# Recurrent levels on one signed distance: one exponential for each level, keys and queries of a level in one array

**Profiler page.** One profiled execution on the slowest core, in us unless ns is written; L12 is line 12 of the kernel. 1 busy time (PEld: TensorE's weight loads), 2 busy tenths in 40 slices (PEclk: granted clock), 3 DMA queues, 4 the chain that ended last, 5 costly groups with the idle time before them and its releaser, 6 DMA issues.

```text
span 2598.7 us, 27920 instructions
## 1 busy us (share of the span) xinstructions
PE 2095.1 (81%) x9856; PEld 1206.3 (46%) x9856; DVE 1134.2 (44%) x2204; ACT 378.6 (15%) x788; POOL 783.7 (30%) x598
## 2 busy tenths in 40 slices
PE   6997889998888999777777777777777776777897
PEld 4775556655467777522222222223222222223566
DVE  3000001011067415876766766766656564443412
ACT  2000001110154001201111111111111101101211
POOL 0000000000000002655555646556555454542410
PEclk9998999999866999999999999999999999998899
DMA  4337989997521335999999999999999999999971
GB/s 161 129 138 295 373 317 343 360 364 273 218 110 65 124 139 199 420 422 421 421 422 421 422 420 421 421 414 411 422 422 421 421 419 421 418 421 384 399 300 68
DMA packets 139862, 854.84 MB, mean 329 GB/s; under 512 B 16385, under 2 KB 17218, under 8 KB 54258
## 3 DMA queue, kind: packets, MB, share of 16 engines
q0 software_dynamic: 85248, 612.41, 57.0%
q1 hardware_dynamic: 53938, 238.80, 24.1%
q10 hardware_dynamic: 576, 2.36, 0.2%
HBM read 844.07 MB, written 9.44 MB: 328 GB/s over the span
## 4 chain that ended last, share of the span: by engine, by line
PE 38%; DMA 38%; DVE 6%; issue 6%; POOL 4%; ACT 3%; SPq 3%; POOLq 0%; DVEq 0%; ACTq 0%
DMA wring<-in_vt,big 21%; PE ps L759 11%; DMA aT<-in_vt,big 9%; PE ps L848 6%; PE ps L1137 6%; DMA big<-in_vt,big 5%; PE ps L1162 4%; POOL big L477 3%; DVE big L1511 2%; PE ps L801 2%; PE ps L864 2%; DMA subk<-in_v 1%; PE ps L1023 1%; SPq L340 1%; PE ps L1153 1%
## 5 line engine op out<-in xcount | busy, mean ns | idle before, releaser
L1511 DVE CUSTOM_DVE_ANT_0 big<-big 128x2048 f32<-128x2048 f32 x288 | 660.2, 2292 | 244.8 <-DMA big<-in_u,big 214.4
L477 POOL DMA_INDIRECT big<-in_u,big x288 | 419.2, 1455 | 393.4 <-DVE big L1493 174.7
L1137 PE MATMUL ps<-aT,wring 128*128 128x512 f32 x816 | 383.9, 615 | 137.7 <-DMA aT<-in_vt,big 137.7
L1137 PE MATMUL ps<-wring 128*128 128x512 f32 x816 | 376.7, 604 | 138.7 <-DMA wring<-in_vt,big 138.7
L1137 PEld LDWEIGHTS ps<-aT,wring 128*128 128x128 f32 x816 | 150.5, 194 | 371.1 <-issue 201.0
L1137 PEld LDWEIGHTS ps<-wring 128*128 128x128 f32 x816 | 147.7, 191 | 366.9 <-issue 188.7
L1137 PE MATMUL ps<-big,wring 128*128 128x512 f32 x416 | 192.8, 606 | 71.8 <-DMA big<-in_vt,big 71.8
L671 ACT ACTIVATE wring<-ident,big 128x128 f32<-128x128 f32 x256 | 101.9, 400 | 1010.7 <-PE ps L1137 1010.7
L447 POOL DMA_DIRECT2D big<-in_s x8 | 4.6, 571 | 735.2 <-PE ps L877 714.7
L485 POOL DMA_INDIRECT aT<-in_vt,big x114 | 151.6, 1330 | 210.5 <-PE ps L1137 171.8
L848 PE MATMUL ps<-aT,wring 128*128 128x288 f32 x768 | 206.7, 424 | 1.4 <-ACT big L546 1.4
(11 more groups left out here) (306 smaller groups left out, 2029.8 us busy)
## 6 DMA issues: line engine op xcount, KB each, us to landing
big<-in_kT SPq DMA_DIRECT2D x128, 512.0 KB, 6.1
wring<-in_w_in SPq DMA_DIRECT2D x48, 1024.0 KB, 6.2
big<-in_v SPq DMA_DIRECT2D x48, 512.0 KB, 6.8
wring<-in_v SPq DMA_DIRECT2D x32, 512.0 KB, 5.3
states<-in_v SPq DMA_DIRECT2D x32, 512.0 KB, 5.8
wring<-in_w_out SPq DMA_DIRECT2D x16, 1024.0 KB, 4.8
big<-in_w_ple SPq DMA_DIRECT2D x9, 1024.0 KB, 26.1
subk<-in_v SPq DMA_DIRECT2D x16, 512.0 KB, 7.0
```

What stands on the lines that cost most here:

```text
L477: pool.indirect_dma_start(uring[j % UR], None, A["u"], bass.IndirectOffsetOnAxis(ap=eidx[:, j:j + 1], axis=0)).then_inc(u_in[j % UR], 16)
L1137: mm = pe.matmul(ps[:, 4 * t + c, :], diag[:, j % 4, :], vring2[j % VR][:, c * 512:(c + 1) * 512], start=(j % P == 0), stop=(j % P == P - ...
L1511: dve.tensor_tensor_reduce(prod, uring[j % UR], cnat[:, tile_of(j), :], 1.0, 0.0, ALU.mult, ALU.add, hid[:, j:j + 1]).then_inc(u_read, 1)
```

**Starting point.**

| | us |
|---|---|
| time before, median of 3 runs | 2596.06 |
| lowest, highest | 2591.31, 2597.27 |
| profiled execution: span from first to last instruction | 2598.7 |
| busy in it: TensorE, VectorE, ScalarE, GpSimd | 2095.1, 1134.2, 378.6, 783.7 |
| the levels (727 to 830 us of the span): length | 102.8 |
| busy in the levels: TensorE, VectorE, ScalarE, GpSimd | 88.84, 78.97, 51.25, 6.94 |

**Task.**

```python
b = jnp.cumsum(ac, axis=2)                       # log of the forget gates, summed over time
decay = jnp.exp(jnp.where(causal, b[:, :, :, None, :] - b[:, :, None, :, :], -jnp.inf))
scores = jnp.einsum('bhtsd,bhsd->bhts', qc[:, :, :, None, :] * decay, kc)
o = jnp.einsum('bhtd,bhde->bhte', qc * jnp.exp(b), S) + jnp.einsum('bhts,bhse->bhte', scores, vc)
```

**Patch.**

`distances` subtracts so that the result is the exponent itself: mid - b for the first half of a block and b - mid for the second, with mid the value of b at the block's middle, both in one array `decay[m % 2]`. `decays` is a single Exp in place, instead of two Relu and two Exp over two further arrays. `decayed` multiplies the first halves of the blocks of the keys and the second halves of the blocks of the queries, both into one array `scaled[m % 2]`. `level` takes this one array for both operands; the mask keeps only the products of a first-half key with a second-half query. `decay` and `scaled` have two buffers each.

```diff
--- before.py
+++ after.py
@@ -122,7 +122,8 @@
         flata = aT[:, :, :].rearrange("p k n -> p (k n)")
         chunk = [r[:, i * GH * N:(i + 1) * GH * N].rearrange("p (h n) -> p h n", n=N)
                  for r in (flatx, flata) for i in range(4)]
-        cumb, dist_e, eq, ek, qs, ks = chunk[0:6]
+        cumb, dist_e, eq, ek = chunk[0:4]
+        decay, scaled = [dist_e, eq], chunk[4:6]
         osq = flatx[:, 0:8 * N].rearrange("p (j n) -> p j n", n=N)
         st = states[:, :, :].rearrange("p s c -> p (s c)")
         gatt, gatt_s, gatt_top = st[:, 0:1024], st[0:TS, 1024:1152], st[:, 1152:1664]
@@ -572,10 +573,7 @@
 
                 n = N if m < 2 else T
                 act.wait_ge(exps_in, m + 1)
-                act.activation(eq[:, :, 0:n], dist_e[:, :, 0:n], ACT.Relu, scale=-1.0)
-                own(act.activation(ek[:, :, 0:n], dist_e[:, :, 0:n], ACT.Relu))
-                act.activation(eq[:, :, 0:n], eq[:, :, 0:n], ACT.Exp, scale=-1.0)
-                act.activation(ek[:, :, 0:n], ek[:, :, 0:n], ACT.Exp, scale=-1.0).then_inc(exps_out, 1)
+                act.activation(decay[m % 2][:, :, 0:n], decay[m % 2][:, :, 0:n], ACT.Exp).then_inc(exps_out, 1)
 
 
             def prompt_exps(h):
@@ -926,7 +924,7 @@
 
             def level(m):
                 pe.wait_ge(lev_in, m + 1)
-                q_, k_ = (qs, ks) if m else (proj[:, QG:QG + 4, :], proj[:, KG:KG + 4, :])
+                q_, k_ = (scaled[(m - 1) % 2],) * 2 if m else (proj[:, QG:QG + 4, :], proj[:, KG:KG + 4, :])
                 if m == len(LEVELS) + 1:
                     for h in range(GH):
                         mm = pe.matmul(ps[:, 0, h * P:(h + 1) * P], k_[:, h, 0:P], q_[:, h, P:T], start=True, stop=True)
@@ -1320,20 +1318,25 @@
 
 
 
+            def halves(a, m, later):
+
+                B, n = 2 << m, N if m < 2 else T
+                return a[:, :, 0:n].rearrange("p h (c x) -> p h c x", x=B)[:, :, :, later * B // 2:(later + 1) * B // 2]
+
             def distances(m):
-                B = 2 << m
                 n = N if m < 2 else T
-                blocks = lambda a: a.rearrange("p (c x) -> p c x", x=B)
-                for h in range(GH):
-                    src = blocks(cumb[:, h, 0:n])
-                    ins = dve.tensor_tensor(blocks(dist_e[:, h, 0:n]), src, src[:, :, B // 2 - 1:B // 2].broadcast_to([P, n // B, B]), ALU.subtract)
+                for later in range(2):
+                    b_ = halves(cumb, m, later)
+                    mid = halves(cumb, m, 0)[:, :, :, (1 << m) - 1:1 << m].broadcast_to(list(b_.shape))
+                    first, second = (b_, mid) if later else (mid, b_)
+                    ins = dve.tensor_tensor(halves(decay[m % 2], m, later), first, second, ALU.subtract)
                 ins.then_inc(exps_in, 1)
 
             def decayed(m):
-                n = N if m < 2 else T
                 dve.wait_ge(exps_out, m + 1)
-                dve.tensor_tensor(qs[:, :, 0:n], proj[:, QG:QG + 4, 0:n], eq[:, :, 0:n], ALU.mult)
-                dve.tensor_tensor(ks[:, :, 0:n], proj[:, KG:KG + 4, 0:n], ek[:, :, 0:n], ALU.mult).then_inc(lev_in, 1)
+                for later, src in enumerate((proj[:, KG:KG + 4, :], proj[:, QG:QG + 4, :])):
+                    ins = dve.tensor_tensor(halves(scaled[m % 2], m, later), halves(src, m, later), halves(decay[m % 2], m, later), ALU.mult)
+                ins.then_inc(lev_in, 1)
                 dve.wait_ge(lev_in, m + 2)
 
             def add_level(m):
```

**Outcome.** New time over old: 0.9956, so close to no change.

The kernel after takes 2590.72 us (median of 7 runs, 2575.16 to 2593.59), the kernel before in the same comparison 2599.56 us (median of 7): 8.8 us less by the medians, whose quotient is 0.9966. The ratio estimated from all runs is 0.9956, with a 95% interval of 0.9937 to 0.9976. So it is faster, by 0.24 to 0.63%; the forecast was 15 us less. The executions of the kernel after lie up to 18 us apart, more than the change brings, so a single execution doesn't show the gain.

What follows compares the result with a forecast made beforehand. Levels of 12.89 us, handed around by three engines, would next be limited by TensorE; 1.7 us for each of eight levels, about 13.5 us, plus 1.5 us from the first sum to 15 us less: 2581 us, range 2570 to 2592.

Steps and rivals of the forecast that it cites:

- ScalarE's four passes: Recurrent levels: four passes a level, the first 1.06 us, become one; VectorE stood idle 2.19 us waiting for ScalarE.
- the idle time: VectorE's 2.19 us wait for ScalarE before the score scaling in each level, claimed to go.
- half products: VectorE, each level: two products of 1.23 us over 1,024 columns become two over 512, estimated at 0.65 us each.
- the next limit: Recurrent levels: TensorE limits next at a granted clock of 0.63, so a level gains only 0.9 us.
- TensorE's way: One level, from its level products to the end of its attention values: 11.97 us at a granted clock of 0.63.
- VectorE's own way: VectorE's way through a level, shrinking by 1.1 us plus up to 2.19 us, to some 9.7 us.
- the size of the gain of a level: Eight recurrent levels: 1.7 us each, taken as the middle, about 13.5 us in all.
- denser work: TensorE in the levels: the clock may be granted more often, and a level then approaches VectorE's 9.7 us.
- another 1.5 us for the first: First level, where nothing overlaps ScalarE's passes: a further gain of 1.5 us.
- the expected length: A level with the clock granted more often: approaching VectorE's 9.7 us.
- a way to a slower end: All levels at clock 0.50 instead of 0.63: TensorE busy 14.4 us, a level about 15 us, end near 2612 us.

**Why the prediction had the direction and the limit right, and the gain too high.**

The main cause: in the recurrent levels the change takes 10.35 us off a stretch of 106.60 us, because a level was a cycle through VectorE and ScalarE of 12.88 us and is now bound by TensorE's queue, 11.55 us at a granted clock of 0.65 of the full one. Everything behind the levels takes as long as before in these traces, 1766.8 us against 1766.6 us, so the gain reaches the end: 8.8 us by the medians, ratio 0.9956 (0.9937 to 0.9976). The forecast was 2581 us, 15 us less; 2590.72 us lies inside its range of 2570 to 2592 us, near the upper end. Of the 9.7 us between them 6.2 us are gain that didn't come; the other 3.5 us are the base, as the forecast counted from 2596.06 us and the kernel before takes 2599.56 us over seven runs.

- That ScalarE's four passes held up VectorE was right. They were 31% of the chain of waits; after the change they are one pass of 1.05 us, and VectorE's wait for ScalarE ahead of the score scaling is gone. That the idle time would go with it was wrong: VectorE now waits there for TensorE's score products. Over the same stretch, 728 to 824 us, this was 11.0 us in five waits before, and is 11.6 us in six after. The profile puts those six down to no engine ("issue"), but in one middle level of the kernel after the score products end at 783.09 us and the scaling starts at 783.20 us. The waits before and after (waiting line, what it waited for, us in total, times, longest):

```profile
DVE aT L1379 <- ACT aT L585: 11.0, 5, 2.2
```

```profile
DVE aT L1382 <- issue: 11.6, 6, 3.1
```

- That half products take about 0.65 us each was right: 0.689 us is the mean of one over 512 columns and 0.756 us over 576, where blocks are only 2 and 4 columns long, so interleaved operands cost nothing that could be seen. The Trainium skill, "VectorE: DVE Perf Modes", section "The TRN2 errata — SBUF-src ops pay a fixed extra latency per instruction", gives (N + 151) / 0.96 ns for an fp32 `tensor_tensor` add over N columns. The traces agree for these products: the formula gives 691, 757 and 1,224 ns for 512, 576 and 1,024 columns, and the traces have 689, 756 and 1,225 ns.
- That TensorE would become the next limit was right. With three quarters of one TensorE product taken out of each level, the new kernel's last four levels take 10.34 to 10.95 us instead of 11.55 us; with the same product taken out of the old kernel they stay at 12.88 us. TensorE's way itself had been put at 11.97 us and came out at 11.55 us. VectorE's own way had been put at 9.7 us; it came out longer where the clock was low, 10.34 us at 0.67 with that product taken out, because it runs through TensorE's score products.
- What failed is the size of the gain of a level. The prediction expected that denser work might bring TensorE a higher clock, and took 1.7 us for each of eight levels, as the middle between 0.9 us at the old clock and the 3.2 us down to VectorE's 9.7 us (the middle is 2.05 us), and another 1.5 us for the first. Measured were 0.70 us up to the first level's products, and then 0.50, 0.57, 1.34, 1.31, 1.33, 1.33 and 3.27 us. TensorE's busy share in a middle level rose from 88 to 95%, but the granted clock only from 0.63 to 0.65. At a clock that stays there, VectorE's shorter way is worth nothing beyond 11.55 us. The 0.50 and 0.57 us belong to the two intervals with 32 more columns a head in TensorE's level products, where it is busy for 12.0 and 12.1 us instead of 11.0 us; the forecast took all levels to be like the middle one that it was worked out from.
- Where the higher clock was granted, the expected length was there: 9.61 us at 0.86 in the last interval, and in another execution 9.30 us at 0.87 and 9.82 us at 0.85. Which interval has it is a matter of the execution: in the other one the last interval took 11.75 us at 0.65. So the 3.27 us gained in the last interval, against 1.33 us in the middle ones, are in part luck. The Trainium skill, "TensorE: Matmul & The Clock Gate", section "What's actually happening", says that this clock has two states, 1.2 GHz by default and 2.4 GHz as a result of activity. The trace agrees on the levels: inside one middle level of the kernel after the granted clock is 0.50 from 779.2 to 781.6 us, 1.00 from 782.0 to 784.8 us and 0.50 again from 785.6 us on, so that 0.65 for the whole level is the share of time at either one. That more activity brings more of the higher one isn't borne out by the step from 88 to 95% busy.
- The first of the eight turns, given 1.7 and another 1.5 us, brought 0.70 us, because there ScalarE's copies now wait for TensorE's transposes. The timeline of the kernel after, right behind the last table load (start, length, engine, operation, idle before):

```profile
728.68 1.15 ACT L576 ACTIVATE xT<-xT 128x1152 f32<-128x1152 f32 x1
...
730.42 2.82 PE L983 MATMUL ps<-ident,big 128*128 128x128 f32 x12 [5.43 <-DVE big L1396]
...
731.57 0.60 ACT L601 ACTIVATE big<-ps 128x512 f32<-128x512 f32 x1 [1.74 <-PE ps L983]
...
733.92 0.80 PE L959 MATMUL ps<-big 128*128 128x128 f32 x2 [0.68 <-ACT big L601]
```

ScalarE has its one pass done at 729.83 and then stands idle 1.74 us before its first copy, until TensorE's transposes bring something to copy; before the change it came to the copy right from its last pass. The 0.70 us come from the single exponential: with it alone this turn takes 15.16 us as in the kernel after, with half products alone 15.86 us as in the kernel before.

- In the traces the two halves of the change don't add. One exponential in place of four passes alone took 5.43 us off the levels in one execution and 7.24 us in another; half products alone took 7.58 us off; both took 10.35 us, and 12.20 us in another execution. Each shortens the same cycle, and what both would save together goes beyond the point where TensorE holds the level: with half products alone TensorE was already busy 11.24 us of a level of 11.82 us and waited the other 0.58 us for a copy by ScalarE. In time, half products alone measured a ratio of 0.9956 (0.9937 to 0.9975), as much as the whole change, and one exponential alone 0.9975 (0.9961 to 0.9990); the intervals are too wide to show by the times alone that the halves don't add.

The forecast also named a way to a slower end, a level of about 15 us at a clock of 0.50. It didn't come about in the kernel after, but its price is right: with one exponential and full products, one level ran at 0.50 throughout and took 14.83 us, where the kernel before takes at most 13.26 us from one level's products to the next one's.

**What to carry to other kernels.**

When a cycle through several engines is shortened, write down for each engine the length of its own queue for one turn, waits for other engines included: the next longest is about where the turn ends up, here 11.55 us instead of 12.88 us, however much the changed engines save. If that next engine is TensorE, its length depends on the granted clock, and a gain that needs a higher one is a hope until a row shows that it is granted; going from 88 to 95% busy didn't bring it here. Two savings on one cycle are tried one at a time: half products alone measured the same ratio as both.

**What the runs showed of the hardware that was not expected.**

- A level that is bound by TensorE takes 9.3 to 9.8 us at a granted clock of 0.85 to 0.87, 11.5 to 11.8 us at 0.65, and 14.83 us at 0.50, for the same or nearly the same instructions; a level of the kernel before with three quarters of one TensorE product left out, bound by VectorE and ScalarE, took 12.88 us at 0.50 and 12.89 us at 0.63. With load taken off the other engines the time depends on the clock: with the same code, the stretch of the levels took 96.25 us in one execution and 94.40 us in another.
- TensorE busy for 95 to 96% of a level, by the profile, didn't keep the higher clock: a middle level of the kernel after was busy for 10.96 of 11.54 us at 0.65, and the long level with one exponential and full products for 14.25 of 14.83 us at 0.50. What would have kept it up was not tried.
